# Half of the convolution taps on TensorE in column groups, and prompt attention as 24 steps over head pairs

## What was changed

For the convolution 16 of the 31 taps go to TensorE instead of 6. A DMA from ScalarE's queue copies each group of 32 channels four times, each shifted by one column, onto the 128 partitions (`shifts`, in the space of `x`, which is loaded again afterwards); one matmul with 32 output columns then does four taps of 32 channels, and four such matmuls go to the four column groups. GpSimd writes the tap tables, ScalarE rounds the weights of this loop, VectorE does the samples, and the sync queue waits for VectorE's sum instead of the running one. Prompt attention goes in 24 steps `n` of two blocks for both heads of a pair, interleaved in TensorE's halves; GpSimd scales the rows; ScalarE and VectorE each copy one head's transposes; the spreading of the logsumexp is interleaved with later steps.

```diff
-NT = 6
+NT = 16
 NV = CA - NT
@@ sync queue
-                e.wait_ge(cap_out[b], 32 * i + 16)
...
-                        e.wait_ge(conv_done, k - 1)
+                        e.wait_ge(conv_all, k - 1)
...
+            e.wait_ge(part_sum, KD)
+            for hf in range(4):
+                e.dma_start(x[:, 2 * hf:2 * hf + 2, :], ins["xt"][:, 2 * hf:2 * hf + 2, :]).then_inc(xload[hf], 16)
@@ GpSimd, convolution
             for m in range(KD):
+                set_taps(m)
                 if m + 1 < KD:
-                    put(e, "w1", A0, m + 1)
-                    put(e, "w1", A1, m + 1)
-                conv_samples(m)
+                    put_lo(e, "w1", A0, m + 1)
+                    put_lo(e, "w1", A1, m + 1)
                 if m > 0:
                     conv_sum(m - 1)
@@ GpSimd, attention
+            def normalise(n):
+                u, q = n // 4, n % 4
+                e.wait_ge(at_["rs"], n + 1)
+                for hp in range(2):
+                    for i in range(2):
+                        b = 2 * q + i
+                        lo = 0 if PREV[u % 3][b] else P
+                        last = e.tensor_scalar(lg[n % 4][:, hp, i, lo:256], lg[n % 4][:, hp, i, lo:256],
+                                               rsum[:, u, hp, b:b + 1], None, ALU.mult)
+                last.then_inc(at_["norm"], 1)
...
+            for n in range(NQ):
+                normalise(n)
+                if n == 20:
+                    weigh(0)
@@ ScalarE, convolution
+            def act_hi(s, k):
+                e.wait_ge(used[s], n_split("w1", s, k))
+                e.wait_ge(landed[s], 16 * n_land("w1", s, k) + 16)
+                nc.scalar.copy(w_hi[s][:, :], w_raw[s][:, :]).then_inc(hi_done[s], 1)
+            def shift_rows(m):
+                e.wait_ge(job_free[1], m + 1)
+                if m >= 2:
+                    e.wait_ge(part_sum, m - 1)
+                for g in range(4):
+                    for j in range(4):
+                        e.dma_start(shifts[m % 2][32 * j:32 * j + 32, g, :],
+                                    full[m % 2][32 * g:32 * g + 32, NV + j:NV + j + XW]).then_inc(shifted[m % 2], 16)
...
-                for i in range(NT):
-                    w = P_DW + m * CA + NV + i
-                    last = nc.scalar.activation(diag[m % 2][:, i, :], eye, ACT.Identity, scale=prm[:, w:w + 1])
@@ ScalarE, attention
+            for n in range(NQ):
+                turned_away(n)
+                if n + 2 < NQ:
+                    exps(n + 2)
...
@@ VectorE, convolution: after tap w = 10 to 13
+                        e.tensor_tensor(prod[:, t, :, :], rows[:, :, t:t + CA],
+                                        prm[:, P_DW + m * CA:P_DW + m * CA + CA].unsqueeze(1).to_broadcast([P, NS, CA]),
+                                        ALU.mult).then_inc(smp_part, 1)
...
+                e.tensor_reduce(ysmp[:, :, :], prod[:, :, :, :], AX, ALU.add).then_inc(smp_part, 1)
@@ VectorE, attention
+            for n in range(NQ):
+                turned_away(n)
+                if n + 1 < NQ:
+                    inverse_sums(n + 1)
+                if n + 2 < NQ:
+                    logits(n + 2)
+                if n % 2 == 1:
+                    values_away(n)
...
@@ TensorE, attention
+            for n in range(NQ):
+                turn(n)
+                if n + 2 < NQ:
+                    scores(n + 2)
...
+                if 1 <= n < 19:
+                    sample_values(17 + n)
+                values(n)
+                if 14 <= n < 17:
+                    spread(0, n - 14)
@@ TensorE, convolution
-                    for i in range(NT):
-                        lo = NV + i + 512 * hf
-                        mm = e.matmul(bank[hf][:, :], diag[m % 2][:, i, :], full[m % 2][:, lo:lo + 512],
-                                      start=(i == 0), stop=(i == NT - 1))
+                    for d in range(NT // 4):
+                        for g in range(4):
+                            lo = 4 * d + 512 * hf
+                            mm = e.matmul(bank[hf][32 * g:32 * g + 32, :], cwd[m % 2][:, 4 * g + d, :],
+                                          shifts[m % 2][:, g, lo:lo + 512], start=(d == 0), stop=(d == NT // 4 - 1))
```

More of the change, by code:

```diff
@@ L153, in program @@
         tsam = at("tsam", [P, KD, TSAM], F, o_c)
[L154 to L157, removed]
+        ysmp = at("ysmp", [P, TS_, NS], F, o); o += 128
+        o_e = o
+        cwd = [at(f"cwd{i}", [P, NT, 32], F, o + 128 * NT * i) for i in range(2)]
+        o += 256 * NT
         part = at("part", [P, TP], F, o); o += 4096
+        prod = at("prod", [P, TS_, NS, CA], F, o); o += 3968
+        shifts = [at(f"shifts{i}", [P, 4, XW], F, 16 * XW * i) for i in range(2)]
         assert o <= ARENA, o
@@ L473, in program @@
         hist_in, cap_out = [sem(f"hist_in{i}") for i in range(2)], [sem(f"cap_out{i}") for i in range(2)]
-        conv_done, ln_dve = sem("conv_done"), sem("ln_dve")
+        conv_done = sem("conv_done")
         conv_half = [sem(f"conv_half{i}") for i in range(2)]
         centred = sem("centred")
-        diag_set, part_sum, part_out, conv_all = sem("diag_set"), sem("part_sum"), sem("part_out"), sem("conv_all")
+        taps_set, part_sum, part_out, conv_all = sem("taps_set"), sem("part_sum"), sem("part_out"), sem("conv_all")
+        shifted = [sem(f"shifted{i}") for i in range(2)]
         FF = [dict(conv=[sem(f"f{l}_conv{w}") for w in range(2)], op1=[sem(f"f{l}_op1{w}") for w in range(2)],
@@ L558, in as_residues, with turned_half, spread_half @@
             return a.rearrange("p (i r) -> p r i", r=DIL[g])
+        def turned_half(copy, n, hp):
+            u, q = n // 4, n % 4
+            src, dst = bank[4 + hp], pt[n % 2][:, hp, :]
+            if u % 3 < 2:
+                lo = 0 if PREV[u % 3][2 * q] else P
+                return copy(dst[:, lo:512], src[:, lo:512])
+            return copy(dst.rearrange("p (b k) -> p b k", b=2)[:, :, P:256],
+                        src[:, :].rearrange("p (b k) -> p b k", b=2)[:, :, P:256])
+        def spread_half(copy, j, gg, hb):
+            d, rows, src = DIL[gg], mix[j][0][gg], bank[4 + hb]
+            if d == 1:
+                return copy(rows[:, 512 * hb:512 * hb + 512], src[:, :])
+            return copy(as_residues(rows[:, :], gg)[:, d // 2 * hb:d // 2 * (hb + 1), :],
+                        src[:, :].rearrange("p (r i) -> p r i", r=d // 2))
         block = enter(nc.Block())
@@ L750, in _, with set_taps @@
             pool_lo(e, 0, ada_bufs)
[L752 to L768, removed]
+            def set_taps(m):
+                if m >= 2:
+                    e.wait_ge(part_sum, m - 1)
+                e.tensor_tensor(cwd[m % 2][:, :, :], ident[:, P:P + 32].unsqueeze(1).to_broadcast([P, NT, 32]),
+                                prm[:, P_CW + NT * m:P_CW + NT * m + NT].unsqueeze(2).to_broadcast([P, NT, 32]),
+                                ALU.mult).then_inc(taps_set, 1)
             def conv_sum(m):
@@ L912, in act_attention, with exps, turned_away, logs @@
         def act_attention(e):
[L914 to L924, removed]
-                last.then_inc(at_["exp"], 1)
+            def exps(n):
+                u, q = n // 4, n % 4
+                e.wait_ge(at_["nm"], n + 1)
+                for hp in range(2):
+                    for i in range(2):
+                        b = 2 * q + i
+                        lo = 0 if PREV[u % 3][b] else P
+                        last = nc.scalar.activation(lg[n % 4][:, hp, i, lo:256], lg[n % 4][:, hp, i, lo:256], ACT.Exp,
+                                                    bias=stat[:, 1, u, hp, b:b + 1], accum_out=stat[:, 2, u, hp, b:b + 1])
+                last.then_inc(at_["exp"], 1)
+            def turned_away(n):
+                e.wait_ge(at_["t_done"], TURN[n] + 1)
+                if n >= 2:
+                    e.wait_ge(at_["pv"], n - 1)
+                turned_half(nc.scalar.copy, n, 0).then_inc(at_["t_act"], 1)
+            def logs(j):
+                e.wait_ge(at_["rs"], 12 * j + 12)
+                nc.scalar.activation(stat[:, 2, 3 * j:3 * j + 3], stat[:, 2, 3 * j:3 * j + 3], ACT.Ln).then_inc(at_["ln"], 1)
+            def spread_away(j, gg):
+                e.wait_ge(at_["t_done"], SPREAD[3 * j + gg] + 1)
+                if j == 1:
+                    e.wait_ge(at_["pv"], NQ)
+                spread_half(nc.scalar.copy, j, gg, 0).then_inc(at_["t_act"], 1)
             def weights(j):
@@ L935, in outputs @@
                     e.wait_ge(at_["z"], 3 * j + gg + 1)
-                    nc.scalar.copy(o_hi[:, 2 * gg + j, 0:TP], orow[gg][:, :]).then_inc(at_["hi"], 1)
+                    nc.scalar.copy(o_hi[:, 2 * gg + j, 0:TP], orows[j][gg][:, :]).then_inc(at_["hi"], 1)
             exps(0)
[L939 to L973, removed]
@@ new lines, in act_attention @@
+            exps(1)
+            e.wait_ge(handoff, 5)
```

(193 more changed lines are left out.)

270 lines of the change are left out of this document (85 added, 185 removed).

## What the kernel has to compute

```python
def _conformer_conv(h, hist, w1, b1, dw, dwb, ln_g, ln_b, w2, b2):
    u = h @ w1 + b1
    a, g = jnp.split(u, 2, axis=-1)
    full = jnp.concatenate([hist, a * jax.nn.sigmoid(g)], axis=1)
    y32 = _dwconv(full, dw) + dwb              # 31 taps, 1024 channels
    ...                                        # layer norm over channels
    return jax.nn.silu(y) @ w2 + b2, full[:, -30:]

def _prompt_dilated(q, k, v, bias_g, dil, span):   # blocks of 128 rows
    s = jnp.einsum('nbqhd,nbkhd->nbhqk', qb, kk) * (HEAD_DIM ** -0.5)
    logits = jnp.where(valid, s + bias, NEG_INF)
    lse = jax.nn.logsumexp(logits, axis=-1)
    o = jnp.einsum('nbhqk,nbkhd->nbqhd', jnp.exp(logits - lse[..., None]), vv)
    return o, lse

def _dilated_mixer(h, kv_groups, ...):
    ...
    alpha = jax.nn.softmax(jnp.stack(lses, axis=2), axis=2)
    return (o * alpha[..., None]).reshape(N, T, ATT_WIDTH) @ w_o
```

## Baseline

| what | value |
|---|---|
| profiled execution, its own time | 2993.15 us |
| its span in the profile | 2991.4 us |
| TensorE matmul busy | 2668.0 us (89%) |
| VectorE / ScalarE / GpSimd busy | 1322.1 / 988.8 / 1135.5 us |
| 200 to 395 us (convolution): TensorE / VectorE / GpSimd busy | 170.57 / 159.61 / 148.97 us of 195 |
| the same: granted TensorE clock, DMA rate | 0.93, 108 GB/s |
| 1800 to 1912 us (attention): TensorE / VectorE / ScalarE / GpSimd busy | 93.37 / 33.22 / 30.72 / 0.00 us of 112 |
| the same: granted TensorE clock, DMA rate | 0.64, 52 GB/s |
| one convolution tap on VectorE into `ycv`, 128x1024 (96 of them) | 1492 ns |
| one conditioning group in the chain, 16 TensorE instructions in four column groups | 1.85 us |
| its turn in the chain | 0.79 us |

### Profiler output for the unedited kernel

The page is one execution under the profiler, slowest core; times in us unless marked ns, Lnnn a source line. Parts: engine busy times, 40 slices in busy tenths (PEclk is TensorE's granted clock), DMA queues, the critical chain, the costliest instruction groups (busy, mean ns, idle before and its releaser), DMA issues.

```text
span 2991.4 us, 39178 instructions
## 1 busy us (share of the span) xinstructions
PE 2668.0 (89%) x15546; PEld 2491.6 (83%) x15546; DVE 1322.1 (44%) x1493; ACT 988.8 (33%) x2272; POOL 1135.5 (38%) x695
## 2 busy tenths in 40 slices
PE   4689887889999999999698988776899999999995
PEld 3567663789999999999698986655899999999995
DVE  4597876436334333333621202255463344333335
ACT  4211112424343343333511202232353443334333
POOL 2577775316333333444241300012363433333440
PEclk7799998799999999999899956566999999999998
DMA  6232326203433333311022161101011111111101
GB/s 248 104 113 87 135 85 233 85 0 108 151 119 136 117 116 117 116 43 52 19 92 68 47 231 39 54 22 39 25 63 50 43 59 49 43 43 43 43 29 64
DMA packets 83591, 249.09 MB, mean 83 GB/s; under 512 B 25472, under 2 KB 35520, under 8 KB 82144
## 3 DMA queue, kind: packets, MB, share of 16 engines
q1 hardware_dynamic: 83424, 246.58, 23.6%
HBM read 231.72 MB, written 58.67 MB: 97 GB/s over the span
## 4 chain that ended last, share of the span: by engine, by line
PE 74%; POOL 9%; issue 5%; DVE 4%; DMA 4%; ACT 2%; SPq 1%; POOLq 0%; DVEq 0%; ACTq 0%
PE bank L254 42%; PE bank L1388 15%; PE bank L270 5%; POOL tsam L764 3%; PE bank L1471 2%; POOL w_hi L236 2%; PE bank L1497 2%; POOL w_lo L240 2%; DMA w_raw<-in_ws 2%; DMA w_mod<-in_wm 1%; PE bank L1511 1%; PE bank L1431 1%; PE bank L293 1%; POOL tsam L759 1%; PE bank L364 1%
## 5 line engine op out<-in xcount | busy, mean ns | idle before, releaser
L254 PE MATMUL bank<-h_hi,w_hi 128*128 128x352 f32 x2832 | 619.5, 327 | 66.4 <-issue 42.0
L254 PE MATMUL bank<-h_hi,w_lo 128*128 128x352 f32 x2832 | 613.5, 324 | 0.0
L254 PE MATMUL bank<-h_lo,w_hi 128*128 128x352 f32 x2832 | 613.3, 325 | 0.0
L254 PEld LDWEIGHTS bank<-h_hi,w_hi 128*128 128x128 f32 x2832 | 485.0, 190 | 82.8 <-issue 56.6
L254 PEld LDWEIGHTS bank<-h_hi,w_lo 128*128 128x128 f32 x2832 | 489.3, 189 | 0.0
L254 PEld LDWEIGHTS bank<-h_lo,w_hi 128*128 128x128 f32 x2832 | 484.5, 189 | 0.0
L1098 DVE SCALAR_TENSOR_TENSOR cv<-u,cwb,cv 128x1072 f32<-128x1072 f32 x88 | 151.8, 1724 | 744.6 <-ACT cv L861 744.6
L236 POOL CAST w_hi<-w_raw 128x1024 fp32r<-128x1024 f32 x182 | 254.3, 1398 | 589.3 <-PE bank L254 369.1
L240 POOL TENSOR_TENSOR w_lo<-w_raw,w_hi 128x1024 fp32r<-128x1024 f32 x182 | 470.1, 2583 | 14.6
L459 ACT ACTIVATE tb<-bank,mod 128x352 f32<-128x352 f32 x552 | 260.3, 542 | 243.7 <-PE bank L1388 160.1
L721 POOL TENSOR_TENSOR z_lo<-cv,z_hi 128x1024 fp32r<-128x1024 f32 x44 | 110.6, 2515 | 601.9 <-ACT z_hi L879 601.9
(11 more groups left out here) (223 smaller groups left out, 3194.2 us busy)
## 6 DMA issues: line engine op xcount, KB each, us to landing
w_raw<-in_ws SPq DMA_DIRECT2D x182, 512.0 KB, 3.4
w_mod<-in_wm SPq DMA_DIRECT2D x112, 512.0 KB, 5.8
out_kvs<-in_cache SPq DMA_DIRECT2D x8, 4088.0 KB, 18.7
w_raw<-in_att SPq DMA_DIRECT2D x36, 512.0 KB, 3.4
out_kvs<-in_cache SPq DMA_DIRECT2D x8, 1016.0 KB, 6.7
x<-in_xt SPq DMA_DIRECT2D x4, 1056.0 KB, 11.8
out_yt<-x SPq DMA_DIRECT2D x8, 528.0 KB, 2.9
out_kt<-kst SPq DMA_DIRECT2D x6, 528.0 KB, 3.1
```

Source lines behind the costliest of these rows:

```text
L254: mm = e.matmul(bank[3 * b + c][:, 0:CW], w[s][:, kk * P:(kk + 1) * P], a[:, kk, c * CW:(c + 1) * CW], start=(kk == 0 and q == 0), stop=(k ...
```

## Expected

The prediction took GpSimd's ring to bound the convolution loop before and TensorE after, and attention's steps to be serial. From 2993 us it subtracted 55 (convolution) and 83 (attention): 2855 us, 8 times in 10 between 2805 and 2920.

## Measured

The edit saved 3.6% of the run time.

The changed kernel takes 2880.57 us, the median of four runs from 2878.36 to 2887.35, beside 2989.09 us for the kernel before. The ratio is 0.9638, with a 95% interval from 0.9607 to 0.9669: 108.5 us less. The profiled execution took 2881.68 us, its span is 2879.7 us, 111.7 us less than before.

The account below looks back on a forecast made before the run.

Parts of the forecast that it names:

- a ring through GpSimd: Convolution loop before: GpSimd makes weight halves, sums samples, adds to running sum, then frees the fetch; about 49.1 us a chunk.
- The size of TensorE's work: Convolution loop, per chunk: products, conditioning groups, turns and taps need 36.4 us of TensorE, which becomes the bound.
- the ten taps taken from VectorE: Convolution loop: VectorE loses ten taps of 1.49 us, gains some 5 us for samples, about 40 to 31 us.
- shifted copies add 2.1 MB ..., so I estimate 40 us: Convolution loop: copies add 2.1 MB to about 5 MB a chunk, so 40 us a chunk beside TensorE's 36.4.
- seven periods: Convolution loop of eight chunks: seven periods, from about 49.1 to 40 us each, give 64 us.
- The reload: Convolution stage: loading x again takes back about 5 to 10 us of the 64, leaving 55 us gained.
- with stalls 24 steps take 160 us, and the mixing at the ends adds 45: Prompt attention: 24 steps with stalls plus mixing make 205 us, from 288 us, a gain of 83.
- Its step: Prompt attention, wide branches: transposes 2.1 us, copy and reciprocal 0.7, four GpSimd scalings at 0.8 each; 6 us a step.
- The overlap of the heads: Prompt attention: two heads share TensorE in scores and values; named within the 6 us step, no separate size.
- the 83: Prompt attention: gain in us, from 288 us (1800.6 to 2088.5) to 205 us.
- The strongest way to slower: Convolution loop: copies and weights share a 108 GB/s queue, 66 us a chunk, 119 us lost, 3029 us; slower 0.03.

## Looking back

### Why the prediction was right in its direction and 26 us too low

**The main cause.** The kernel became 108.5 us faster, from 2989.1 to 2880.6 us; 2855 us was forecast, with a range from 2805 to 2920. Two causes are shown by runs. In the convolution, the sync queue no longer waits for GpSimd's running sum before it fetches weights: with that wait alone changed, the kernel before took 2947.3 us instead of 2988.9. In attention, two heads' scores and values run in TensorE at the same time: when TensorE was made to finish one head before the other, the changed kernel took 2933.6 us instead of 2880.6. A third is read from traces alone: at the start of the loop the rounding of the weights left GpSimd, where one cast had taken 20.9 us beside VectorE's taps, and the first period of the loop became 18 us shorter; with the wait alone changed it stayed at 60.3 us, and with the samples' taps put back on GpSimd but not the rounding it was 46.5. No run moved the rounding alone.

Two pieces of the change did not help. With six taps on TensorE as before, no shifted copies and no reload of x, and all else of the change, the kernel took 2848.2 us, so the taps in column groups with their copies and the reload cost 32 us. With the rows scaled by VectorE it took 2881.4 us, so the scaling on GpSimd is worth nothing.

**Right: the loop hung on a ring through GpSimd.** The forecast read the ring off the chain of waits: weights land, are rounded and split, samples, running sum, then the next fetch. The size of TensorE's work was nearly right too: 36.4 us a chunk were forecast, and it was busy for 188.2 of 208 us, which is 37.5 us a chunk of 41.4; the sixteen taps took 7.07 us where 7.4 were forecast. But TensorE did not become the bound: it waited 3.8 us a chunk. It is the bound with six taps and no copies, busy for 210.0 of 210 us.

**Missing: the ring needed only one cut.** The forecast set the ten taps taken from VectorE (from about 40 to 31 us a chunk) and the work taken from GpSimd beside that cut and did not price them apart. VectorE had time for its taps: with 25 taps and the samples it was busy for 209.8 of 210 us and TensorE never waited. With the samples' taps put back on GpSimd the period stayed at 41.4 us. Once the wait was gone, six taps at 10.40 us gave 39.4 us a chunk.

**The step that failed in the loop: "shifted copies add 2.1 MB ..., so I estimate 40 us".** The copies were priced by their bytes. They cost by their issues: sixteen on ScalarE's queue at 0.64 us each, 10.4 us, with the copy that TensorE waits for behind them in order. TensorE's idle of 3.8 us follows, and the first nine matmuls of the next product then run slower (product 13.4 instead of 11.9 us; granted clock 0.54, near the lower level of 1.2 GHz, for some 3 us after the gap, and 0.95 over the loop against 1.00 without the gap). The period came to 41.4 us; that this lies near the 40 forecast is luck, since the price was for something else. The sum of "seven periods" at 9.1 us each, 64 us, came to 58.4: six gave 40.4 us (48.2 to 41.5 us each), and the first gave 18.0, where the trace shows the rounding off GpSimd, which the forecast had not priced.

The reload was forecast at 5 to 10 us; with it and the last chunk's copies the way from the last product to the next layer's was 126.3 us, 12 us longer than before and 17 us longer than without them. In all this stage gave 46 us where 55 were forecast. With ScalarE's copy of the tap sums put ahead of the issues the kernel took 2898.8 us: a state write that the weight fetch stands behind then took 17.6 us to land instead of 11.9. So that run does not confirm the price of the issues; it rests on the trace, which shows ScalarE's copy waiting for nothing else.

**The step that failed in attention: "with stalls 24 steps take 160 us, and the mixing at the ends adds 45".** Its step was transposes, copy and row scaling, one after the other, 6 us. That held for the first three steps, 5.7 to 5.9 us, and in part by luck: eight transposes took 1.1 us and not 2.1, four scalings 3.6 us and not 3.2. Two things are missing from the sum. The sample values, 1.9 us a step, or 3.5 us where the granted clock was down (0.54 in the mean from 1798 to 1844 us, near the lower level of 1.2 GHz), stand between the other products, and TensorE holds the chain from about step 5 on: steps 3 to 17 took 7.2 us each. And the mixing of the first pair's branches does not lie at the ends: it stands on VectorE's part of the chain within the last six steps, which took 50.5 us, 8.4 each. The steps took 176 us (1760.3 to 1936.2), the parts before and behind 51 us: 227 us instead of 205. These are readings of the chain; no run took out the sample values or the mixing.

The overlap of the heads was named in the forecast in half a sentence; without it the stretch took 279 us, so it carries 52 of the 61 us, with an estimated 2 us for the waits that kept the heads apart.

**Not in the sum.** The part between the query products and the first prompt scores became 11 us shorter. In the kernel before, the last part of the sample rows' work stood there on the chain, 11.3 us from 1789.3 to 1800.6; now the prompt scores come ahead of it, and part of it lies inside the 227 us. Attention from the query products to the output product so gave 72 us in all; the 83 were forecast for the part from the first prompt scores on, which gave 61. No run tested this order.

**The strongest way to slower did not come.** It took the copies and the weights to share a queue that moves only 108 GB/s. The copies went on ScalarE's queue, and the two queues together moved 185 GB/s in the loop; with six taps and no copies the sync queue alone moved 143. The low rate before was no limit.

The Trainium skill, "TensorEngine Tiling (Array Packing)", section "Key Properties", says that tiles of the array operate in parallel, and its section "Performance Considerations" gives two-fold row tiling for a contraction of 64. The traces agree, and the gain here is 1.76: scores of two heads, with a contraction of 64, took 33.3 us overlapped and 58.6 us one after the other, at a granted clock of 0.68 in both stretches.

### What to carry to other kernels

Where an engine's work ends in a semaphore that the fetching queue waits for, look for that ring in the chain of waits and cut it with the weakest wait that is enough, before moving work between engines. Price a copy made of many small transfers by its issues as well as its bytes, on the queue that issues them, with everything that stands behind in order. When a change of many parts gains, put each part back alone: here the taps in column groups, with their copies and the reload, cost 32 us.

### What the runs showed of the hardware

A GpSimd cast of 128x1024 that took 1.04 us with VectorE idle (at 28 us of the kernel before) took 20.88 us in the kernel before, beside VectorE's taps that followed one another without a gap, and ended 0.9 us after the last of them. The timeline of the kernel before (start us, us, engine, line, operation):

```profile
101.54 20.88 POOL L236 CAST w_hi<-w_raw 128x1024 fp32r<-128x1024 f32 x1 [19.28 <-DMA w_raw<-in_ws]
...
120.24 1.28 DVE L1296 SCALAR_TENSOR_TENSOR ycv<-full,prm,ycv 128x1024 f32<-128x1024 f32 x1
```

With only the sync queue's wait changed it took 21.45 us in the same place. In the kernel with six taps, which rounds on ScalarE, the cast took 1.04 us, and the second chunk's first product began at 109.2 us, against 125.8 us in the kernel before.

The Trainium skill, "SBUF — State Buffer", section "Who interferes with whom", says that a VectorE instruction with two SBUF inputs contends with a GpSimd instruction that reads SBUF, and that the shared ports they contend for are an exclusive lock. The trace agrees that they contend, and it shows more: the cast did not end while sixteen such instructions that began after it followed one another.

Overlap of two heads in TensorE did not depend on their matmuls being issued in alternation: issued in runs of two blocks a head, the scores took 33.8 us beside 33.3. The values took 35.1 us beside 29.4, and the kernel 2881.2 us beside 2880.6.
